# Second block's first half spread evenly among the expert rows, with most of the down product's second half moved into them

## The diff under test

Inside the rows the second block's steps get new places and rates: 4.8 steps of a product with 256 columns a row, 2.5 of the output product (512 columns), 3 taps of the convolution, 2 of the down product. Before, they were 4 (up product 5), 2, 4 and 2. The up product starts at row 145 instead of 162, the down product at 218 instead of 233. Of the down product's second half 28 of 44 steps move among the rows, with the turn of tile 2 ahead of them; 16 stay behind the rows, and the last turn (tile 3) stands after ten of them. The three weight chunks of that half no longer wait for the end of the gathers; the chunks behind them do. GpSimd builds the taps' diagonals at three gathers of four. The last tile's turned sum goes to VectorE's PSUM banks, and VectorE adds it to X from there, where ScalarE copied it to SBUF first. The steps of norm and turn at a tile's start move to earlier rows, and each tile has its own cell for the variance.

```diff
-ADD_AT, BACK_AT, NORM_AT, TURN_AT, EXP_AT = 1, 3, (7, 10, 13), 15, 119
+ADD_AT, BACK_AT, NORM_AT, TURN_AT, EXP_AT = 1, 3, (6, 8, 9), 10, 119
...
-IN2_FROM, TAPS_FROM, SUM1_AT, SUM2_AT, REST_FROM = 20, 46, 80, 88, 78
-POOL_OUT_AT, POINT_FROM, DIAG_AT, ROWS_AT = 112, 114, 112, 124
-MIX_OUT_FROM, NORMED_AT, UP_FROM, DOWN_FROM = 132, (143, 151), 162, 233
-DIAGS_AT, SUMS_AT = 50, 82
+WIDE, HALVES, TAPS, DOWNS = (24, 5), (5, 2), (3, 1), (2, 1)
+DOWN_IN_ROWS, LAST_TURN = 72, 82
+IN2_FROM, TAPS_FROM, REST_FROM, SUM1_BLOCK, SUM2_BLOCK = 13, 33, 74, 3, 8
+POOL_OUT_AT, POINT_FROM, DIAG_AT, ROWS_AT = 103, 105, 109, 116
+MIX_OUT_FROM, NORMED_AT, UP_FROM, DOWN_FROM = 117, (127, 134), 145, 218
+DIAGS_AT, SUMS_AT = 38, 82
...
-    return range(*(min(max(rate * (row + i - first), 0), total) for i in (0, 1)))
+    return range(*(min(max(rate[0] * (row + i - first) // rate[1], 0), total) for i in (0, 1)))
...
+def diag_gather(g):
+    return DIAGS_AT + 4 * g // 3
...
-                if i == CNUM["down_a"] + 3:
+                if i == CNUM["in2"]:
                     sp.wait_ge(s["uv_used"], NSEL * NT - 4)
...
-                for c in part(r, IN2_FROM, 4, 12 * KD):
+                for c in part(r, IN2_FROM, WIDE, 12 * KD):
                     in2_step(c)
-                for c in part(r, TAPS_FROM, 4, 4 * CONV_K):
+                for c in part(r, TAPS_FROM, TAPS, 4 * CONV_K):
                     tap_step(c)
...
-                for c in part(r, MIX_OUT_FROM, 2, 4 * KD):
+                for c in part(r, MIX_OUT_FROM, HALVES, 4 * KD):
                     mix_out_step(c)
...
-                for c in part(r, UP_FROM, 5, 2 * NF * KD):
+                for c in part(r, UP_FROM, WIDE, 2 * NF * KD):
                     up_step(c)
-                for c in part(r, DOWN_FROM, 2, 2 * NF):
-                    down_step(0, c)
+                for c in part(r, DOWN_FROM, DOWNS, DOWN_IN_ROWS):
+                    if c == 2 * NF:
+                        turn_block("xn3", 2, "aa")
+                    down_step(*divmod(c, 2 * NF))
...
-            turn_block("sum_out", NT - 1, "aa")
-            turn_block("xn3", 2, "dd")
-            for c in range(2 * NF):
-                if c == 16:
-                    turn_block("xn3", 3, "dd")
-                down_step(1, c)
+            turn_block("sum_out", NT - 1, "dd")
+            for c in range(DOWN_IN_ROWS, 4 * NF):
+                if c == LAST_TURN:
+                    turn_block("xn3", NT - 1, "dd")
+                down_step(*divmod(c, 2 * NF))
+            pe.wait_ge(s["a_free"], FIRST_A["xn3_2"] + 2)
...
             sum_out(NT - 1)
-            added(NT - 1)
+            for half in range(2):
+                b = take()
+                xs = X[:, NT - 1, 512 * half:512 * half + 512]
+                link(tt(xs, xs, b, ALU.add), "d_free")
             layer_rows("xn3", NT - 1, X[:, NT - 1, :], HN[:, NT - 1, :])
```

More of the change, by code:

```diff
@@ L121, in part, with row_of @@
 def part(row, first, rate, total):
-    return range(*(min(max(rate * (row + i - first), 0), total) for i in (0, 1)))
+    return range(*(min(max(rate[0] * (row + i - first) // rate[1], 0), total) for i in (0, 1)))
+def row_of(c, first, rate):
+    return first + (rate[1] * (c + 1) - 1) // rate[0]
 def up_row(u):
-    return UP_FROM + (8 * u + 7) // 5 + LAG + 3
+    return row_of(8 * u + 7, UP_FROM, WIDE) + LAG + 3
+SUM1_AT, SUM2_AT = row_of(8 * SUM1_BLOCK, REST_FROM, WIDE), row_of(8 * SUM2_BLOCK, REST_FROM, WIDE)
+YAM_AT = row_of(63, IN2_FROM, WIDE) + 5
+def diag_gather(g):
+    return DIAGS_AT + 4 * g // 3
 CH = 4096
@@ L142 @@
     ("first2", 4, 0), ("s3", 1, 0), ("s2", 1, 0), ("second2", 4, 0), ("yT2", 4, 0), ("s", 4, 0), ("wo2", 8, 0), ("pq2", 16, 0), ("last_s", 8, 0), ("acc", 0, 8), ("back0", 2, 0), ("turn0", 2, 0),
[1 row of a table removed]
-    ("sum2", 1, 0), ("in2d", 11, 0), ("pool_a", 8, 0), ("point_a", 8, 0), ("rows", 4, 0), ("back2", 2, 0), ("wout_a", 4, 0),
-    ("xn4_a", 4, 0), ("up_a", 44, 0), ("down_a1", 2, 0), ("back3", 2, 0), ("xn3_b", 0, 4), ("down_a0", 2, 0),
+    ("back1", 2, 0), ("turn1", 2, 0), ("in2a", 12, 0), ("taps", 4, 0), ("in2b", SUM1_BLOCK, 0), ("sum1", 1, 0),
+    ("in2c", SUM2_BLOCK - SUM1_BLOCK, 0), ("sum2", 1, 0), ("in2d", 16 - SUM2_BLOCK, 0), ("pool_a", 8, 0), ("point_a", 8, 0),
+    ("rows", 4, 0), ("wout_a", 4, 0), ("back2", 2, 0),
+    ("xn4_a", 4, 0), ("up_a", 44, 0), ("down_a1", 2, 0), ("xn3_2", 2, 0), ("down_a0", 2, 0), ("back3", 0, 2), ("xn3_3", 0, 2),
     ("in2", 24, 4), ("ln", 0, 2), ("yb", 0, 8), ("pw", 0, 8), ("wout", 1, 7), ("up", 22, 0), ("down", 2, 2), ("end", 0, 0),
@@ L234, in in2_job @@
         return FIRST_A["in2a"] + b
-    if b == 12:
-        return FIRST_A["in2b"]
-    return FIRST_A["in2c"] + b - 13 if b < 17 else FIRST_A["in2d"] + b - 17
+    for name, first in (("in2d", 12 + SUM2_BLOCK), ("in2c", 12 + SUM1_BLOCK), ("in2b", 12)):
+        if b >= first:
+            return FIRST_A[name] + b - first
 PQ_THIRD = [8, 9, 10, 11, 4, 5, 6, 7, 12, 13, 14, 15, 0, 1, 2, 3]
@@ L1219, in early_block @@
             def early_block(r):
-                for c in part(r, IN2_FROM, 4, 12 * KD):
+                for c in part(r, IN2_FROM, WIDE, 12 * KD):
                     in2_step(c)
-                for c in part(r, TAPS_FROM, 4, 4 * CONV_K):
+                for c in part(r, TAPS_FROM, TAPS, 4 * CONV_K):
                     tap_step(c)
[L1225 to L1231, removed]
+                for c in part(r, REST_FROM, WIDE, 16 * KD):
+                    if c == KD * SUM1_BLOCK:
+                        pe.wait_ge(s["a_free"], FIRST_A["taps"] + 4)
+                        sums(CVA)
+                    if c == KD * SUM2_BLOCK:
+                        pe.wait_ge(s["convsq_a"], 1)
+                        sums(SQA)
                     in2_step(12 * KD + c)
-                for m in part(r, POOL_OUT_AT, 4, 8):
+                for m in part(r, POOL_OUT_AT, (4, 1), 8):
                     if m == 0:
@@ L1236, in early_block @@
                     pool_out(m)
-                for c in part(r, POINT_FROM, 4, 32):
+                for c in part(r, POINT_FROM, WIDE, 32):
                     point_step(c)
                 if r == ROWS_AT:
-                    pe.wait_ge(s["rowdiag"], 8)
+                    pe.wait_ge(s["rowdiag"], 4)
                     for i in range(4):
                         product("a", [(cc("ones"), ROWDIAG[:, 512 * i:512 * i + 512])])
-                for c in part(r, MIX_OUT_FROM, 2, 4 * KD):
+                for c in part(r, MIX_OUT_FROM, HALVES, 4 * KD):
                     mix_out_step(c)
@@ L1702, in early_evictions @@
                         tell(A(CVA[:, m, :], take()[:, 0:TA], ACT.Identity, bias=vv("b_conv", m)), "a_free")
[L1703 to L1707, removed]
+                for c in part(r, REST_FROM, WIDE, 16 * KD):
+                    if c == KD * SUM1_BLOCK:
+                        tell(A(MEANA, take()[:, 0:TA], ACT.Copy, scale=1.0 / RD), "a_free")
+                    if c == KD * SUM2_BLOCK:
+                        tell(nc.scalar.copy(RSTDA, take()[:, 0:TA]), "a_free")
                     if c % KD == KD - 1:
                         in2_copy(12 + c // KD)
-                for m in part(r, POOL_OUT_AT, 4, 8):
+                for m in part(r, POOL_OUT_AT, (4, 1), 8):
                     tell(A(MGA[:, m, :], take()[:, 0:TA], ACT.Copy, scale=vv("pool_scale", m)), "a_free")
-                for c in part(r, POINT_FROM, 4, 32):
+                for c in part(r, POINT_FROM, WIDE, 32):
                     if c % 4 == 3:
@@ L1725, in early_evictions @@
                             turned_block(GAA, t, k0, lambda k: modc[:, 24 + k:25 + k], lambda k: modc[:, 16 + k:17 + k])
-                for c in part(r, UP_FROM, 5, 2 * NF * KD):
+                for c in part(r, UP_FROM, WIDE, 2 * NF * KD):
                     if c % KD == KD - 1:
                         up_copy(c // KD)
[L1729 to L1733, removed]
+                for c in part(r, DOWN_FROM, DOWNS, DOWN_IN_ROWS):
+                    if c == 2 * NF - 2:
+                        act.wait_ge(s["ff_a"], NF // 2)
+                    if c == 2 * NF:
+                        turned_both(2)
+                    if c % (2 * NF) >= 2 * NF - 2:
+                        tell(nc.scalar.copy(downed(c % 2, 1 - c // (2 * NF)), take()), "a_free")
             def gelu_pair(J):
@@ L1837, in _ @@
                 evictions(NT - 1, k)
-            sum_back(NT - 1)
             roots(ffv(NT - 1))
@@ L2467, in layer_step @@
                 if step == 0:
[L2468 to L2473, removed]
-                elif step == 1:
[L2475 to L2480, removed]
+                    variance(t)
+                elif step == 1:
+                    inverse_root(t)
                 else:
@@ L2507, in added, with variance @@
                 link(tt(X[:, t, :], X[:, t, :], HN[:, t, :], ALU.add))
-            def variance(st, src):
+            roots_wanted = {}
+            def variance(t):
```

(54 more changed lines are left out.)

## The program it belongs to

```python
def peer_ffn(h, w_pq, sub_keys, expert_u, expert_v):       # end of the first block
    ...
        gate = jax.nn.softmax(top_s, axis=-1).astype(hb.dtype)
        u = expert_u[idx]                                  # 128 rows of 1024 for each token
        act = jax.nn.gelu(jnp.einsum('thkd,td->thk', u, hb), approximate=False)
        vv = expert_v[idx]
        return jnp.einsum('thk,thkd->td', gate * act, vv)

def second_block(x, c, w_ada, b_ada, w_in, ...):
        h = layer_norm(x) * (1.0 + sc1[:, None]) + sh1[:, None]
        proj = h @ w_in[l]
        ...
        ya = a_val * jax.nn.sigmoid(a_gate)
        ya = causal_dwconv(ya, w_dw_a[l], b_dw_a[l])       # 31 taps
        ya = jax.nn.silu(layer_norm(ya, ln_a_g[l], ln_a_b[l]))
        ya = ya @ w_pw_a[l]
        pooled = causal_multiscale_pool(u_pool)
        yb = jnp.einsum("bsgc,gcd->bsgd", pooled, w_pool[l]).reshape(bsz, s, D_MODEL)
        ...
        mix = merged @ w_out[l]
        x = layer_norm(ALPHA * x + g1[:, None] * mix, ln1_g[l], ln1_b[l])
        h = layer_norm(x) * (1.0 + sc2[:, None]) + sh2[:, None]
        up = causal_dwconv(h @ w_up[l], w_dw_f[l], b_dw_f[l])
        v, gt = jnp.split(up, 2, axis=-1)
        f = (jax.nn.gelu(gt) * v) @ w_down[l]              # 2816 -> 1024
        x = layer_norm(ALPHA * x + g2[:, None] * f, ln2_g[l], ln2_b[l])
```

## Baseline

| | |
|---|---|
| median of 3 runs | 2399.47 us (2392.83 to 2400.25) |
| the profiled execution | 2395.59 us, span 2393.4 us |
| TensorE busy | 2064.7 us, 86% |
| VectorE busy | 1548.3 us, 65% |
| ScalarE busy | 1185.2 us, 50% |
| GpSimd busy | 730.0 us, 30% |
| gathers of expert rows | 512, 536.90 MB of 721.35 MB moved |

### Its profile

The page is one execution under the profiler, slowest core; times in us unless marked ns, Lnnn a source line. Parts: engine busy times, 40 slices in busy tenths (PEclk is TensorE's granted clock), DMA queues, the critical chain, the costliest instruction groups (busy, mean ns, idle before and its releaser), DMA issues. The chain is left out here.

```text
span 2393.4 us, 34819 instructions
## 1 busy us (share of the span) xinstructions
PE 2064.7 (86%) x13348; PEld 1612.7 (67%) x13348; DVE 1548.3 (65%) x3473; ACT 1185.2 (50%) x2319; POOL 730.0 (30%) x605
## 2 busy tenths in 40 slices
PE   8999999988878766676678999876999999999998
PEld 5456788687556555555567788755888756869863
DVE  6677865777887657667566776556766642955432
ACT  3134321157775666666776567768776740211110
POOL 2000000024443334555544896333333310600000
PEclk9999899999979966666679999987999999999999
DMA  5330224569999999999999999999999994354431
GB/s 190 134 104 1 96 84 161 184 243 421 418 421 416 416 415 421 417 421 417 415 412 414 391 362 416 415 418 414 410 413 412 411 359 175 129 180 152 164 141 70
DMA packets 158597, 721.35 MB, mean 301 GB/s; under 512 B 10080, under 2 KB 13408, under 8 KB 92384
## 3 DMA queue, kind: packets, MB, share of 16 engines
q0 software_dynamic: 73728, 536.90, 54.7%
q1 hardware_dynamic: 84704, 182.23, 21.0%
HBM read 717.00 MB, written 2.10 MB: 300 GB/s over the span
## 5 line engine op out<-in xcount | busy, mean ns | idle before, releaser
L2658 DVE CUSTOM_DVE_ANT_0 AR<-AR,HN 128x1024 f32<-128x1024 f32 x512 | 642.3, 1258 | 405.6 <-DMA AR<-in_uv,C 219.2
L2908 POOL DMA_INDIRECT AR<-in_uv,C x512 | 616.4, 1204 | 921.7 <-PE PD L1266 725.3
L1266 PE MATMUL PD<-C,AR 128*128 128x128 f32 x4096 | 664.9, 317 | 269.1 <-ACT AR L1832 267.0
L1266 PEld LDWEIGHTS PD<-C,AR 128*128 128x128 f32 x4096 | 559.1, 164 | 408.9 <-ACT AR L1832 366.6
L1832 ACT ACTIVATE AR<-AR,SC 128x1024 f32<-128x1024 f32 x512 | 588.2, 1149 | 16.7
L1828 ACT ACTIVATE SC<-SC 128x1 f32<-128x1 f32 x512 | 103.4, 202 | 349.1 <-DVE SC L2658 347.8
L1199 PE MATMUL PA<-HT,WR 128*128 128x256 f32 x704 | 168.7, 386 | 12.8 <-DMA WR<-in_w_up 12.8
L1830 ACT ACTIVATE SC<-SC,C 128x1 f32<-128x1 f32 x512 | 150.9, 295 | 16.6
L1199 PEld LDWEIGHTS PA<-HT,WR 128*128 128x128 f32 x704 | 130.4, 194 | 29.5 <-DMA WR<-in_w_up 14.4
L712 PE MATMUL PA<-HT,WR 128*128 128x256 f32 (+1 forms) x480 | 125.4, 422 | 0.0
L1386 PE MATMUL PA<-AR,WR 128*128 128x256 f32 x576 | 124.5, 379 | 0.0
(11 more groups left out here) (518 smaller groups left out, 3021.2 us busy)
## 6 DMA issues: line engine op xcount, KB each, us to landing
WR<-in_w_up SPq DMA_DIRECT2D x22, 2048.0 KB, 18.8
WR<-in_w_in SPq DMA_DIRECT2D x17, 2048.0 KB, 8.9
WR<-in_w_ada SPq DMA_DIRECT2D x12, 2048.0 KB, 8.3
WR<-in_w_down SPq DMA_DIRECT2D x9, 2048.0 KB, 7.9
WR<-in_w_pq SPq DMA_DIRECT2D x4, 2048.0 KB, 28.9
AR<-in_uv,C POOLq DMA_INDIRECT x512, 14.8
WR<-in_w_out SPq DMA_DIRECT2D x4, 2048.0 KB, 19.1
AR<-in_w_pq SPq DMA_DIRECT2D x3, 2048.0 KB, 10.0
```

Of the source, the lines that this page charges most:

```text
L1266: ins = nc.tensor.matmul(acc[i // 4][:, P * (i % 4):P * (i % 4) + P], uv_row(j, D + P * i, D + P * i + P), ident, start=(k == 0 and i % 4 ...
L2658: ttr(uv_row(j, 0, D), uv_row(j, 0, D), HN[:, t, :], 1.0, 0.0, ALU.mult, ALU.add, DOT[:, j:j + 1]).then_inc(s["dots"], 1)
L2908: nc.gpsimd.indirect_dma_start(uv_row(ring_slot(turn), 0, 2 * D), None, uv, bass.IndirectOffsetOnAxis(ap=IDX[:, t % 2, i:i + 1], axis=0),) ...
```

## A guess before measuring

The prediction took expert-row transfers to bound the row stage and TensorE the stretch behind it: -24.9 + 13.9 - 9 = -20 us, from 2399.5 to about 2379 us, 2367 to 2392 in eight of ten cases.

## Measured

The kernel now needs 0.52% less time.

| | before | changed |
|---|---|---|
| median | 2398.12 us (4 runs, 2392.83 to 2400.25) | 2384.42 us (4 runs, 2383.37 to 2386.88) |
| ratio | | 0.9948, 95% interval 0.9934 to 0.9963 |
| span of the profiled execution | 2393.4 us | 2381.2 us |

The kernel is faster by 0.52%, some 13 us (13.7 between the medians); the two profiled executions differ by 12.2 us. The two executions are best compared from the first dot product of tile 2 on, since in the executions of this study that point lies anywhere from 1188.9 to 1194.6 us with the code ahead of it unchanged but for the places and cells of a tile's norm steps. The rows of tiles 2 and 3 begin there, earlier than the 1220 us given above.

The account below looks back on a forecast made before the run.

Parts of the forecast that it names:

- The rows are bound by transfers: In the row stage the DMA engines are busy throughout, at some 415 GB/s wherever the other engines keep up.
- 13.9 us for 5.77 MB of weights: In the row stage, three weight chunks now loaded ahead of the last gathers add 13.9 us at 415 GB/s.
- 24.9 us off the end: Behind the rows, where TensorE sets the time, 28 steps at 0.86 us and a 0.87 us turn leave.
- 9 of 10 us of transfer time won back: In the rows from 1360 to 1450 us, busy GpSimd costs an estimated 10 us; 9 counted as won.
- Three taps a row and diagonals at three gathers of four: In the early convolution's rows, these let GpSimd issue gathers nearly as fast as they land; 9 us won.
- The last turn would not wait: Behind the rows, the last normalised tile is written by 1969.4 and TensorE comes to it about 1972.
- The other side, 20 us of new stalls in the rows: Packed norms, turns and weight loads stall in the rows, delaying gathers; nothing won back, 20 us lost, 2408 us; slower 0.08.

## Afterwards

### Why the prediction came out close, with one term nearly twice too large

The forecast was 2379 us (2367 to 2392), from 24.9 us taken off the end, 13.9 us added to the rows for weights, and 9 us won back in the rows. The measured time is 2384.4 us, ratio 0.9948 (0.9934 to 0.9963): inside the range, but 13.7 us faster where 20 were forecast. What makes the kernel faster is the 28 steps of the down product and the turn that left the stretch behind the rows, where TensorE alone sets the time: from the last dot product to the second half that stretch fell from 46.0 to 23.6 us. What holds the gain down is the weights of these steps: with the steps kept behind the rows, and all else as in the changed kernel, the last 256 gathers (the rows of tiles 2 and 3) take 763.2 us, with them inside 778.2 us. Without the move the kernel takes 2396.8 us, where the kernel before took 2397.5 beside it: all of the gain that the runs show is the moved steps.

- **The rows are bound by transfers: right, and shown.** With all steps in the rows but 4.98 MB of their weights not loaded, the rows were 12.4 us shorter and the time 2373.0 us. At 413 GB/s these bytes are 12.1 us. The moved steps themselves cost little there: with these bytes left out the rows took 2.6 us more than without the steps, and the 0.79 MB still loaded are in that. But there is not much room: then the last rows ran at 2.59 us, TensorE's own time.
- **13.9 us for 5.77 MB of weights: a little low.** The profiles with and without the move differ by 15.0 us and, up to the last dot product, by 6.0 MB (319.2 against 313.2). At 413 GB/s 6.0 MB are 14.5 us. What goes beyond 5.77 MB comes from the last four rows, where either kernel also begins its next 2 MB chunk: in the changed kernel 2.0 MB of the second half's first chunk, without the move an estimated 1.8 MB of the down product's. Waiting with the former until the last row made the rows only 1.1 us shorter.
- **24.9 us off the end: right in kind, 22.4 us measured.** A step was priced at 0.86 us, its time at the full clock. But the rows are now set by their transfers to the very end (3.2 us a row, where TensorE has work for 2.6), and the last two rows have no steps. TensorE idled for 2.03 and 1.04 us around the last row's sum, was granted the half level, 1.2 GHz, and took 1.97 us for the sum's turn and 10.39 us for the next ten steps, which take 1.09 and 8.6 us at the full clock. With the down product two rows later the clock stayed full and the stretch took 21.7 us. The Trainium skill, "TensorE: Matmul & The Clock Gate", section "What's actually happening", has the two levels as 1.2 GHz for an idle and 2.4 GHz for a busy engine; the trace agrees, with 0.50 and 1.00 granted.
- **9 of 10 us of transfer time won back: this is the step that failed.** The rate was indeed raised, from 360, 369 and 379 to 421, 407 and 410 GB/s. But the even spread alone, with the 28 steps and their weights put back behind the rows, shortened the rows by 5.1 us in the profile, lost 1.9 of them behind the rows to the half clock, and in the runs shows no gain (ratio 1.000, 0.9991 to 1.001). The prediction took a fallen GB/s for time of the rows. A row is ready when the last of the sixteen completions of its gather has come, and one of them trails: by 4.6 us at row 64 of the kernel before. While GpSimd issued too slowly, the other fifteen had idle time and the trailing one caught up, to 0.7 us at row 80. The spread alone brought the fifteenth completion of the last row 8.9 us forward, counted from the first dot product of tile 2 (766.2 to 757.3 us), the sixteenth only 5.1 (768.2 to 763.1): the 9 us were there, but not on the engine that the rows wait for. When the shortage was made again in the changed kernel (four taps a row and the pool sums right behind the diagonals), 5.3 us more of transfer time were lost than with a break between them, the trailing fell to 0.1 us at row 80, and the rows ended only 1.1 us later.
- **Three taps a row and diagonals at three gathers of four: the smaller part of the better rate.** With four taps and a diagonal at every gather, but a break of 13 gathers before the pool sums, 3.3 us of transfer time were lost from row 32 to row 96, in the changed kernel 0.5, in the kernel before 10.7. The rows took 0.9 us more than in the changed kernel and the time was 2386.5 us (ratio 0.9957, 0.9942 to 0.9971). Most of what kept the rate down was GpSimd's work without a break, diagonals and then pool sums over some 50 gathers: without the break the loss rose to 8.6 us.
- **The last turn would not wait: right.** The normalised tile was written 5.8 us before TensorE came to it. Adding from PSUM is thus off the path in this trace; no run undid it by itself.
- **The other side, 20 us of new stalls in the rows: did not come.** From 1660 to 1930 the changed kernel moves 412 to 414 GB/s in every 30 us.

In sum, by the profiles, 15.0 us for the bytes less 5.1 from the spread make the rows 9.9 us longer, the stretch behind them is 22.4 us shorter, and 12.5 us remain; the spans differ by 12.2 us. The three terms missed by 2.5, 1.1 and 3.9 us, all to the same side, so no two errors cancelled; the range was wide enough for all three.

### What to carry to other kernels

Moving work under a stage that is bound by transfers is free for its engine, but its operands are bytes: 28 steps worth 24 us behind the rows cost 15 us in them. A rate below its full value is not yet time that can be won; ask first which completion the consumer waits for, and whether that one was ever held up. Where a matmul stage follows one with idle TensorE, price its first microseconds at the half clock, or put work into the last rounds ahead of it.

### What the runs showed of the hardware

One DMA engine of the sixteen trails the others for hundreds of microseconds. In the changed kernel the sixteenth completion of a gather comes 3.2 to 5.5 us after the fifteenth at the five rows looked at, at the last row 5.5 us (1961.8 and 1967.3), and at the end the transfers run at 25 to 27 GB/s, a sixteenth of 413, for some 3 us. The Trainium skill, "DMA: Bandwidth & Descriptors", section "Why a DMA increments its semaphore by 16 and not by 1", says that a gather issued by GpSimd is counted by all sixteen engines, each when its own data has landed, and that only the full sixteen means that all is there; the trace agrees, with sixteen completions a gather and the last dot product starting 0.1 us after the last of them. Which engine trails, and why, stays open. How far it trails is not fixed: where GpSimd issued too slowly for 60 to 90 us it fell below 1 us (0.7 at row 80 of the kernel before; 0.1 with four taps a row and the pool sums right behind the diagonals), where it did so for 30 us to 1.7 us (four taps, with a break ahead of the pool sums).
